# A hybrid encoder layer on eight cores: softmax division moved behind attention, q/k norms read from PSUM, and the second sequence's recurrence run beside its attention

### What does this kernel compute?

```python
u = rms_norm(h, norm_mix[l])
proj = jnp.einsum('bsd,de->bse', u, w_in[l])          # (B, S, 1792)
q, k, v, xl, gl = jnp.split(proj, splits, axis=-1)    # 512 | 128 | 128 | 512 | 512
q = apply_axial_rope(rms_norm(q, q_norm[l]), cos, sin)   # 8 heads of 64
k = apply_axial_rope(rms_norm(k, k_norm[l]), cos, sin)   # 2 heads of 64
attn_out = block_attention(q, k, v)                   # softmax(q k / 8) v, no mask

xc = centred_depthwise_conv(xl, conv_w[l], conv_b[l]) # width 4
# each direction: r, i = sigmoid(block-diagonal gates of xc)
#   a = exp(-8 r softplus(-lam));  inp = sqrt(1 - a^2) * (i * xc);  h_t = a_t h_{t-1} + inp_t
y_fwd = rg_lru_direction(xc, ..., reverse=False)
y_bwd = rg_lru_direction(xc, ..., reverse=True)
lru_out = (y_fwd + y_bwd) * jax.nn.gelu(gl)

mixed = jnp.concatenate([rms_norm(attn_out, out_norm_attn[l]),
                         rms_norm(lru_out, out_norm_lru[l])], axis=-1)
h = h + jnp.einsum('bse,ed->bsd', mixed, w_out[l])
u = rms_norm(h, norm_ffn[l])
ff = jax.nn.silu(u @ w_gate[l]) * (u @ w_up[l])       # width 2816
h = h + ff @ w_down[l]
```

### What does the change do?

- Attention: the result of 16 steps is copied out undivided (both heads in one copy, with the row of sums) and stored in f32; the sums of four head pairs are gathered in a 128x32 tile, inverted and stored, and D multiplies when it loads. The two selector matmuls, the 65x512 reciprocal and the copies around it go.
- Projection: q/k squares are taken by ScalarE from PSUM, the norm multiplies on VectorE from PSUM, rope's sums are on VectorE, and the input squares of both sequences are on ScalarE. The staging tiles are four, x comes in four DMAs, and the gate's GELU is applied by ScalarE in place of the copy out of PSUM.
- Recurrence: four units at a time keep their own tiles, so that Sqrt is taken for four at once; the gate's GELU arithmetic is gone.
- Order: the weight casts are tied to instructions of A; the recurrence of the second sequence (C1) is recorded behind its attention, each of its four channel groups tied to a finished query chunk of B1; the ranks are new.
- Feed-forward: one ring of 6 (later 12) weight tiles serves w_out, w_gate and w_up.

```diff
-            elif t.kind == "OA":
+            elif t.kind == "O":
                 cand = [4]
-            elif t.kind == "OB":
-                cand = [5]
...
+    at_d = [scratch("at_d%d" % s, [4, 4, 2, 64, 512], F32) for s in range(NSEQ)]
+    sm_d = [scratch("sm_d%d" % s, [4, 4, 1024], F32) for s in range(NSEQ)]
+    rs_d = [scratch("rs_d%d" % s, [4, 4, 1024], F32) for s in range(NSEQ)]
...
+        osb = [RB_.alloc([128, 1024], F32) for _ in range(2)]
+        smb = [RB_.alloc([128, 32], F32) for _ in range(2)]
...
-        stg = [RA.alloc([128, 512], F32) for _ in range(2)]
+        stg = [RA.alloc([128, 512], F32) for _ in range(4)]
...
+        def load_w_in(sqid):
+            for n, fc in enumerate(FC_ORDER):
                 P.op("pool", lambda e, fc=fc: e.dma_start(out=w_in_bf[:, fc], in_=w_in[fc]),
-                     writes=[("w_in", fc)], dma="w_in%d" % fc, cost=1.0, nbytes=400000)
-
+                     writes=[("w_in", fc)], dma="w_in%d" % fc, cost=1.0, nbytes=400000,
+                     after=[] if n < 2 else [sqid[2 * min(3, n - 2)]])
...
             def pro1(tc):
+                SS = SSB[tc] = misc()
                 for k in range(8):
-                    xk = "xinA" if k < 4 else "xinB"
-                    if sq_eng == "act":
-                        P.op("act", lambda e, k=k: e.activation(out=xsq[k], in_=xin[:, k, :], func=AF.Square),
-                             reads=[xk], writes=[("xsq", k)], cost=c_act(512), lat=0.25)
-                    else:
-                        P.op("pool", lambda e, k=k: e.tensor_tensor(out=xsq[k], in0=xin[:, k, :],
-                                                                    in1=xin[:, k, :], op=ALU.mult),
-                             reads=[xk], writes=[("xsq", k)], cost=c_pool(512))
+                    xk, b = ("xin", k // 2), k % 4
+                    sqid[k] = P.op("act", lambda e, k=k, b=b: e.activation(out=xsq[b], in_=xin[:, k, :], func=AF.Square),
+                                   reads=[xk], writes=[("xsq", b)], cost=c_act(512), lat=0.25)
+                    mm(SS, ones_bf, xsq[b], k == 0, k == 7, ["cm", ("xsq", b)])
...
+                XB = []
+
                 def s1():
                     X = misc()
+                    XB.append(X)
                     proj(tc, fc, X)
-                    P.op("act", lambda e: e.activation(out=xs[b], in_=X.ap(), func=AF.Copy), reads=[X],
-                         writes=[("xs", b)], cost=c_act(512), lat=0.25)
-                    P.op("pool", lambda e: e.tensor_tensor(out=sqb[b], in0=xs[b], in1=xs[b], op=ALU.mult),
-                         reads=[("xs", b)], writes=[("sqb", b)], cost=c_pool(512))
+                    P.op("act", lambda e: e.activation(out=sqb[b], in_=X.ap(), func=AF.Square),
+                         reads=[X], writes=[("sqb", b)], cost=c_act(512), lat=0.25)
 
                 def s2():
+                    X = XB[0]
                     Y = misc()
                     mm(Y, blk_bf, sqb[b], True, True, ["cm", ("sqb", b)])
                     rstd(Y, 1.0, rsb[b], ("rsb", b))
                     gcol = C_GQ if fc < 4 else C_GK
                     P.op("dve", lambda e: e.scalar_tensor_tensor(
-                        out=qnb[b], in0=xs[b], scalar=col(PR, gcol), in1=rsb[b], op0=ALU.mult, op1=ALU.mult),
-                        reads=[("xs", b), ("rsb", b), "PR"], writes=[("qnb", b)], cost=c_dve(512))
+                        out=qnb[b], in0=X.ap(), scalar=col(PR, gcol), in1=rsb[b], op0=ALU.mult, op1=ALU.mult),
+                        reads=[X, ("rsb", b), "PR"], writes=[("qnb", b)], cost=c_dve(512))
...
-                        P.op("pool", lambda e: e.tensor_tensor(out=qst[o], in0=t1b, in1=t2b, op=ALU.add),
-                             reads=["t1b", "t2b"], writes=[("qst", o)], cost=c_pool(512))
+                        P.op("dve", lambda e: e.tensor_tensor(out=qst[o], in0=t1b, in1=t2b, op=ALU.add),
+                             reads=["t1b", "t2b"], writes=[("qst", o)], cost=c_dve(512))
...
+                    fn, tab = (AF.Copy, None) if fc < 10 else (AF.Gelu_apprx_tanh, "Gelu")
+                    P.op("act", lambda e: e.activation(out=stg[b], in_=X.ap(), func=fn),
+                         reads=[X], writes=[("stg", b)], cost=c_act(512), lat=0.25, tab=tab)
...
+            spots = ticks[0][16:] + ticks[1]
+            for n, (dst, src, keys, ne) in enumerate(jobs):
+                g = n % 4
                 P.op("pool", lambda e, dst=dst, src=src: e.dma_start(out=dst, in_=src),
-                     writes=keys + [("wcast", g)], dma="wcast%d" % g, cost=1.0, nbytes=ne * 4)
-
+                     writes=keys + [("wcast", g)], dma="wcast%d" % g, cost=1.0, nbytes=ne * 4,
+                     after=[spots[n * len(spots) // len(jobs)]])
...
             def finish(qc, j):
-                OA, OB = OT[(qc, j)]
+                O = OT[(qc, j)]
                 n = qc * 4 + j
-                P.op("dve", lambda e: e.tensor_copy(out=osbA[0:65, :], in_=OA.ap()[0:65, :]),
-                     reads=[OA], writes=["osbA"], cost=c_dve(512))
-                P.op("dve", lambda e: e.tensor_copy(out=osbB, in_=OB.ap()),
-                     reads=[OB], writes=["osbB"], cost=c_dve(512))
-                P.op("dve", lambda e: e.tensor_copy(out=dn[64:65, :], in_=osbA[64:65, :]),
-                     reads=["osbA"], writes=["dn"], cost=0.42)
-                P.op("dve", lambda e: e.tensor_copy(out=dn[0:1, :], in_=osbB[0:1, :]),
-                     reads=["osbB", "dn"], writes=["dn"], cost=0.42)
-                P.op("dve", lambda e: e.reciprocal(out=Rrow[0:65, :], in_=dn[0:65, :]),
-                     reads=["dn"], writes=["Rrow"], cost=3.35)
-                P.op("dve", lambda e: e.tensor_copy(out=Rhl[0:65, 0, :], in_=Rrow[0:65, :]),
-                     reads=["Rrow"], writes=["Rhl"], cost=0.42)
-                P.op("dve", lambda e: e.tensor_tensor(out=Rhl[0:65, 1, :], in0=Rrow[0:65, :], in1=Rhl[0:65, 0, :],
-                                                      op=ALU.subtract),
-                     reads=["Rrow", "Rhl"], writes=["Rhl"], cost=c_dve(512))
-                RB = misc()
-                mm(RB, sel_bf[0:65, :], Rhl[0:65, 0, :], True, False, ["cm", "Rhl"])
-                mm(RB, sel_bf[0:65, :], Rhl[0:65, 1, :], False, True, ["cm", "Rhl"])
                 b = n % 2
-                P.op("dve", lambda e: e.tensor_tensor(out=ats[b][0:64, :], in0=osbA[0:64, :],
-                                                      in1=RB.ap()[0:64, :], op=ALU.mult),
-                     reads=[RB, "osbA"], writes=[("ats", b)], cost=c_dve(512))
-                P.op("dve", lambda e: e.tensor_tensor(out=ats[b][64:128, :], in0=osbB[64:128, :],
-                                                      in1=RB.ap()[64:128, :], op=ALU.mult),
-                     reads=[RB, "osbB", ("ats", b)], writes=[("ats", b)], cost=c_dve(512))
-                P.op("sp", lambda e: e.dma_start(out=at_d[sq][qc, :, j, :], in_=ats[b]),
-                     reads=[("ats", b)], writes=[("atd", sq, qc, j)], dma="ats%d" % b, cost=0.06, nbytes=131072)
+                fin[sq][n] = P.op(
+                    "dve", lambda e: e.tensor_copy(out=osb[b][0:65, :], in_=O.ap(1024)[0:65, :]),
+                     reads=[O], writes=[("osb", b)], cost=c_dve(1024))
+                P.op("sp", lambda e: e.dma_start(out=at_d[sq][qc, j].rearrange("u p t -> p u t"),
+                                                   in_=osb[b][0:64, :].rearrange("p (u t) -> p u t", u=2)),
+                     reads=[("osb", b)], writes=[("atd", sq, qc, j)], dma="osd%d" % b, cost=0.06, nbytes=262144)
+                P.op("sp", lambda e: e.dma_start(out=sm_d[sq][qc, j:j + 1], in_=osb[b][64:65, :]),
+                     reads=[("osb", b)], writes=[("smd", sq, qc, j)], dma="oss%d" % b, cost=0.06, nbytes=4096)
+                if j == 3:
+                    r = qc % 2
+                    P.op("sp", lambda e: e.dma_start(out=smb[r], in_=sm_d[sq][qc].rearrange("j (a c) -> (j a) c", c=32)),
+                         reads=[("smd", sq, qc, i) for i in range(4)], writes=[("smb", r)], dma="sml%d" % r,
+                         cost=0.06, nbytes=16384)
+                    P.op("dve", lambda e: e.reciprocal(out=smb[r], in_=smb[r]),
+                         reads=[("smb", r)], writes=[("smb", r)], cost=0.3)
+                    P.op("sp", lambda e: e.dma_start(out=rs_d[sq][qc].rearrange("j (a c) -> (j a) c", c=32), in_=smb[r]),
+                         reads=[("smb", r)], writes=[("rsd", sq, qc)], dma="sms%d" % r, cost=0.06, nbytes=16384)
 
             def emit_pv(si):
                 qc, j, stl = steps[si]
                 if stl == 0:
-                    OT[(qc, j)] = (Bank(P, "OA"), Bank(P, "OB"))
-                OA, OB = OT[(qc, j)]
+                    OT[(qc, j)] = Bank(P, "O", 2)
+                O = OT[(qc, j)]
                 pb = Pb[si % 3]
```

(125 more changed lines are left out.)

192 lines of the change are left out of this document (43 added, 149 removed).

### What did one profiled run look like?

The page is one execution under the profiler, slowest core; times in us unless marked ns, Lnnn a source line. Parts: engine busy times, 40 slices in busy tenths (PEclk is TensorE's granted clock), DMA queues, the critical chain, the costliest instruction groups (busy, mean ns, idle before and its releaser), DMA issues.

```text
span 2258.7 us, 25104 instructions; the slowest of 8 cores (2239.2 to 2258.7 us)
## 1 busy us (share of the span) xinstructions
PE 1890.8 (84%) x8336; PEld 728.6 (32%) x8336; DVE 1191.1 (53%) x1388; ACT 1093.9 (48%) x1345; POOL 365.6 (16%) x244
## 2 busy tenths in 40 slices
PE   4586646636677879999999589799999999999999
PEld 1232212201111222222223234244444444444444
DVE  3265867887988876555455043153443443434332
ACT  3345573769898998999996021021121121212110
POOL 3245567552321410000000000000000000000000
PEclk9898868768887989999999789999999999999999
DMA  9776666563102202111112744634747556474552
GB/s 172 177 169 166 146 148 156 105 156 126 46 29 64 82 28 57 43 47 44 45 45 85 227 146 155 193 125 145 234 140 214 182 168 220 132 232 149 160 158 89
DMA packets 135721, 293.86 MB, mean 130 GB/s; under 512 B 14096, under 2 KB 30608, under 8 KB 134928
## 3 DMA queue, kind: packets, MB, share of 16 engines
q1 hardware_dynamic: 132112, 268.54, 39.0%
q0 software_dynamic: 3488, 23.73, 7.2%
HBM read 269.80 MB, written 65.54 MB: 148 GB/s over the span
## 4 chain that ended last, share of the span: by engine, by line
PE 62%; DMA 11%; DVE 9%; ACT 9%; issue 5%; POOL 2%; another core or an unknown queue 1%; SPq 1%; ACTq 0%; DVEq 0%; POOLq 0%
PE ps_all L481 47%; PE ps_all L738 5%; PE ps_all L783 5%; PE ps_all L786 4%; DMA arena<-wo_s 3%; ACT arena L743 3%; DMA xl_d<-arena 3%; DMA arena<-xT 2%; DMA gl_d<-arena 2%; DVE arena L820 2%; DVE arena L609 1%; DVE arena L890 1%; DMA arena<-wd_s 1%; POOL arena L627 1%
## 5 line engine op out<-in xcount | busy, mean ns | idle before, releaser
L481 PE MATMUL ps_all<-arena 128*128 128x512 bf16 (+1 forms) x6288 | 1481.2, 383 | 283.3 <-ACT arena L564 40.7
L481 PEld LDWEIGHTS ps_all<-arena 128*128 128x128 bf16 x6288 | 606.8, 100 | 1088.2 <-issue 454.5
L743 ACT ACTIVATE arena<-ps_all 128x1024 bf16<-128x1024 f32 x512 | 513.7, 1031 | 42.4 <-PE ps_all L738 16.3
L1015 ACT ACTIVATE arena<-ps_all 128x512 f32<-128x512 f32 x176 | 104.8, 597 | 500.3 <-PE ps_all L481 496.2
L738 PE MATMUL ps_all<-arena 64*128 64x512 bf16 x1024 | 210.2, 406 | 74.7 <-ACT arena L743 59.8
L1017 DVE SCALAR_TENSOR_TENSOR arena<-arena,ps_all 128x512 f32<-128x512 f32 x176 | 120.3, 684 | 199.4 <-ACT arena L1015 198.0
L783 PE MATMUL ps_all<-arena 128*65 128x512 bf16 x512 | 216.1, 424 | 6.1 <-DVE arena L749 6.0
L786 PE MATMUL ps_all<-arena 128*128 128x512 bf16 x512 | 205.2, 402 | 0.1
L1020 DVE SCALAR_TENSOR_TENSOR arena<-arena,ps_all 128x512 bf16<-128x512 f32 x176 | 120.9, 687 | 152.3 <-PE ps_all L481 148.2
L986 ACT ACTIVATE arena<-arena 128x512 bf16<-128x512 f32 x64 | 39.0, 632 | 298.3 <-DVE arena L980 298.1
L738 PEld LDWEIGHTS ps_all<-arena 64*128 64x128 bf16 x1024 | 51.8, 93 | 305.4 <-issue 305.4
(11 more groups left out here) (70 smaller groups left out, 1332.9 us busy)
## 6 DMA issues: line engine op xcount, KB each, us to landing
arena<-wg_s SPq DMA_DIRECT2D x176, 256.0 KB, 2.9
arena<-wu_s SPq DMA_DIRECT2D x176, 256.0 KB, 2.9
arena<-wd_s SPq DMA_DIRECT2D x64, 704.0 KB, 5.7
arena<-xT SPq DMA_DIRECT2D x16, 1024.0 KB, 11.5
arena<-xT SPq DMA_DIRECT2D x32, 512.0 KB, 6.9
arena<-wo_s SPq DMA_DIRECT2D x64, 256.0 KB, 3.9
outT<-arena SPq DMA_DIRECT2D x64, 256.0 KB, 5.6
xl_d<-arena SPq DMA_DIRECT2D x32, 256.0 KB, 5.7
```

The costliest lines, as they stand in the source:

```text
L481: P.op("pe", lambda e: e.matmul(t.ap(n) if ap is None else ap(t), lhsT=lhsT, rhs=rhs, start=start, stop=stop), reads=reads, writes=[t], co ...
L743: P.op("act", lambda e: e.activation(out=pb, in_=T.ap(1024), func=AF.Exp, scale=0.125), reads=[T], writes=[("Pb", si % 3)], cost=c_act(102 ...
L1015: P.op("act", lambda e, G=G, b=b: e.activation(out=tg[b], in_=G.ap(), func=AF.Tanh, scale=0.5), reads=[G], writes=[("tg", b)], cost=c_act( ...
```

### How fast was the old version?

| | |
|---|---|
| time, median of 3 (lowest to highest) | 2261.41 us (2261.19 to 2266.33) |
| profiled execution: its time / span of the slowest core | 2260.34 / 2258.7 us |
| TensorE busy | 1890.8 us (84%) |
| VectorE busy | 1191.1 us (53%) |
| ScalarE busy | 1093.9 us (48%) |
| GpSimd busy | 365.6 us (16%) |
| attention Exps (L743), 512 of them | 513.7 us, 1031 ns each, from 507.5 to 1217.2 us |
| reciprocals of the softmax sums (L757), 32 of them | 107.0 us, 3343 ns each |
| share of the chain that is the DMA of w_out tiles | 3% |

### What was expected?

It took VectorE, GpSimd and DMAs to bound projection, ScalarE attention, TensorE feed-forward. From 2261 us it subtracted 70 (projection), 60 (attention) and 20 (weight ring), giving 2111; it predicted 2110 us, range 2040 to 2185.

### Did it help?

Faster: a run takes 5.2% less time than it did.

The changed kernel takes 2145.09 us (2137.97 to 2148.14) against 2261.3 us: a ratio of 0.9477, 95% interval 0.9449 to 0.9505, 116 us faster. The forecast was 2110 us, 2040 to 2185.

What follows compares the result with a forecast made beforehand.

Steps and rivals of the forecast that it cites:

- The projection stretch: Up to about 507 us, projection and first recurrence share VectorE, GpSimd and DMAs; the change takes 70 us off.
- The reserve: Projection stretch: casts and stores move the same bytes at a DMA share of 0.63, keeping the gain from exceeding 70 us.
- Attention: From 507 to 1218 us, bound by ScalarE; less ScalarE work and less idle time make it 60 us shorter together.
- The division: In attention, removing its long VectorE chain, with 107 us of reciprocals, returns some 20 us of ScalarE's idle time.
- The feed-forward stretch: After attention, 1041 us, bound by TensorE and hardly changing; 20 us expected from hiding waits for w_out tiles.
- the common weight ring: Feed-forward: hides part of the 3% that the chain spends on w_out tiles, 20 us.
- The rival: First attention: idle TensorE's clock stays low, steps outlast their Exp, later work piles up: 2290 us; slower given 0.05.

### Why the total was right and its parts were not

The kernel went from 2261 to 2145 us, 116 us, where 151 were forecast, and inside the range. The main cause, as shown by putting pieces back: the projection stretch, up to the first attention Exp, waits less for transfers and for GpSimd. It is 118 us shorter, and nothing was gained behind it (1751 us before, 1755 after, with eight more of the recurrence's 32 scans in it). With the weight casts released early again the kernel took 39 us more; with GpSimd's squares and sums back, 36 us more; with two staging tiles instead of four, 28 us more; with the old order, 22 us more. Casts, GpSimd's work, the recurrence's GELU arithmetic and the order, put back together, cost 79 us, where one by one they cost 100. The division put back, with one staging tile fewer, cost 36 us, all of it ahead of the first Exp. That 79 and 36 nearly make 116 is no proof that nothing is missing, since these two were not run together.

**The projection stretch: the mechanism was right, the size too small.** The forecast took 70 us off for staging tiles, later casts, relief of VectorE and the missing GELU. Three of these are shown one by one, at 28, 39 and 36 us; the missing GELU is worth 3 us, within the noise. The first attention Exp came 118 us earlier, at 389.5 instead of 507.5 us. ScalarE's wait behind the stores of xl and gl, which hold the recurrence's input and gate, fell from 80 to 64 us (108 with two staging tiles). The norm multiply fell from 1230 to 743 ns in the mean, as the few that had taken up to 8.4 us beside GpSimd's work are gone; the forecast read the mean as the price of each. The reserve that the forecast held back, that casts and stores keep the stretch long because they move the same bytes, was wrong. The stretch moves 65 MB instead of 79, since nine of the 32 casts and part of the recurrence's loads now come later, and it does so at a DMA share of 0.74 instead of 0.70. How the casts are placed also counted: with early casts (69 MB in the stretch) ScalarE waited 90.5 us for x instead of 42.2, and TensorE 93.1 us for the squares of x instead of 20.9. Not all 118 us are gain: 15 of the recurrence's 32 scans had started before the first Exp, and now 7.

**Attention: the step that failed.** The forecast had it 60 us shorter, because ScalarE bounds it and loses work. That was the term that failed: it became 102 us longer, 812.7 instead of 710.7 us, because the forecast left out what else would run there. ScalarE's busy time there grew from 653 to 689 us, since more of the recurrence now falls into it, and its idle time from 57 to 123 us. The waits for the matmuls with V alone make 73 us: the scheduler has put 376 feed-forward matmuls more into attention, between them, and from 565 to 791 us TensorE is busy 219 of 226 us and ScalarE 183. ScalarE's work was no longer what counted. With Square, Tanh and four VectorE passes of the GELU put back, 16 times each, the kernel took only 3 us more, within the noise.

**The division: no gain of its own was shown.** The forecast let the end of its VectorE chain return 20 us of ScalarE's idle time. With two 3.3 us reciprocals added to each head pair, and VectorE busier in attention than in the kernel before (521 against 476 us), the kernel took 12 us more, not clear of the noise by its interval. The division's effect was on the placement of other work: with it in attention, the stretch after the last Exp has 4429 matmuls and takes 1040.6 us, without it 4050 and 942.7 us. But with it attention takes 699 us instead of 813, with 17 us of waits for the V matmuls instead of 73, and the two stretches together take 1740 us with the division and 1755 without. So moving feed-forward work into attention gave 98 us at the end and cost at least as much before. Why the old division kept it out is narrowed, not settled. The time of the added reciprocals drove out 52 matmuls, not 380; what is left are its selector matmuls in the shared PSUM banks, its two result banks, or the feed-forward loads that went with it.

**The feed-forward stretch: wrong.** It was to gain 20 us from the common weight ring. It gained 98, of which 81 are the 376 matmuls that left it. TensorE's idle time there fell by 13 us in the trace (66.6 to 53.5), and by some more in truth, as the 81 matmuls missing from the record count as idle; with two staging tiles, where all 4050 are recorded, it is 46 us. TensorE's waits for w_out tiles, 30.6 us before, are gone from the list of waits; 11 us for w_gate tiles came in their place. The ring was not taken out alone. But with the division back and the ring kept the stretch has the matmuls of before and takes 1040.6 against 1040.5 us: the waits for w_out tiles are gone there too, and those for w_down tiles are 24.5 us instead of 8.2. So no run shows a gain from the ring.

**The rival came early and only in part.** With no recurrence beside the first attention, a half-idle TensorE was to lower its clock and make each step longer than its Exp, up to 2290 us. Over all of attention the granted clock is 0.92 before and after. In its first 120 us, from 390 to 510, it is 0.67, with TensorE busy 64 us and only 44 Exps done. But the recurrence of the first sequence did run there, and ScalarE was busy 90 of the 120 us with it and the Exps; what the low clock cost in this part was not separated. From 510 to 545 us, with attention alone, TensorE was busy 31 of 35 us at a clock of 1.00, and 36 Exps ran: there the steps kept pace with their Exps. From about 550 us, 100 us sooner than before, feed-forward work filled TensorE further, and from 565 to 791 us the clock was 1.00.

The total came near by luck, because errors cancelled: 162 us too little for attention, against 48 us too much for the stretch before it and 78 us too much for the one after, largely the same moved work. Attention and what follows should have been one term: from the first Exp to the end, 1751 us before and 1755 after, with eight more of the recurrence's scans in it.

### What carries over to other kernels?

Stores, loads and background casts cost by when they are issued, not only by their bytes: pacing casts by the consumer's progress and giving stores four buffers instead of two were worth 39 and 28 us of 2145 here. Where a list scheduler fills one engine's gaps with later work, do not book a shorter stage and a shorter tail separately: follow the moved instructions (count them on both sides of a milestone) and add the stretches. An operation's own busy time can matter less than the work that it keeps out of a stretch; adding its busy time alone, as with the two reciprocals, tells the two apart in one run. Look at the middle and the longest duration of a group before taking its mean as a price, and count an engine's table loads with the instructions that they stand before when adding up waits.

### What was not expected of the hardware?

A 65x512 reciprocal takes 3.34 us, and 64 of them more on VectorE, 62 of them (207 us) inside attention, cost 12 us. Sixteen times a 1024-wide Square and Tanh on ScalarE, 22 us more busy time over the span, cost 3 us, although ScalarE was busy 86% of attention (691 of 805 us). A cast from f32 to bf16 that GpSimd issues takes GpSimd only 0.5 us, but the same casts released earlier doubled ScalarE's wait for x, 42.2 to 90.5 us. And waits can stand before a ScalarE table load and not before the copy that it is for: 24.4 us of waiting for a store stood before a single load of 1.28 us.
